# Three edits to the order of ScalarE's and VectorE's work in an encoder layer's attention: Lambda's exponential, the value weights' split, three top-k rounds

## The chip, the cores and the metric

The kernel runs on one core of a Trainium2 chip. The metric is the device time of one execution in microseconds. The engines that matter are TensorE (PE in the profile), VectorE (DVE), ScalarE (ACT), GpSimd (POOL) and the queue that issues loads (SP). Each works through its own list of instructions in order; they meet only at semaphores.

## The reference

One layer of a streaming encoder on 576 tokens (64 of a sample stream with 256 cached positions, 512 of a prompt), model width 1024. What the change touches is the token mixing:

```
lam = exp(sum(lam_q1*lam_k1)) - exp(sum(lam_q2*lam_k2)) + 0.8 - 0.6*exp(0)
h = modulate(rms_norm(x), shift, scale)
qa, ka, va, qi, ki, wi, qb, kb, vb, ga, gb = split(h @ w_in)      # q and k parts are rotated
A: score = relu(qi . ki) weighted by wi, summed over 8 heads; keep the top k keys of a query
   (80 of 320 keys for the sample, 128 for a prompt query); softmax attention over these
B: o = (softmax(q1 k1) - lam * softmax(q2 k2)) @ vb, normalised per head
```

After it come gates, output projections and a SwiGLU block, which the change leaves alone.

## The kernel before

Every matrix product is made of three 32-bit passes: a weight is split into a rounded part (`whi`, a copy by ScalarE, the function `hi`) and a rest (`wlo`, a subtraction by GpSimd, `lo`), and likewise the activations. A projected tile of 128 columns is 8 contraction steps, each of 3 passes in 2 halves: 24 pairs of matmuls (L1622). Tiles go in turn into two PSUM buffers `pj`, so a tile can start only when the tile two before it has been evacuated. There are three weight slots, so `hi` and `lo` of a weight wait for the tile three before it.

The order of the work is written out by hand in `schedule()`, one list of steps that every engine walks, each doing its part of a step:

* Rotary tiles. The first five (`ROPES[:N_KI]`) are the indexer's key tile ki and its query tiles qi 0 to 3. At a step ("end", c) ScalarE evacuates the tile (`rope_evac`, L818 to L821), VectorE rotates it (`turns_of`, L558 to L567). At ("split", c) ScalarE writes the rounded part (L834 or L837), VectorE the rest (L1299 or L1304). At ("hi", c) ScalarE rounds the weight three tiles ahead (L740), and GpSimd makes its rest (L1099). The first two tiles, ki and qi 0, are computed by TensorE before the list begins.
* Value weights, `wv_h` and `wv_l`, in eight parts of 128 x 648. `hi_v(k)` (ScalarE, L744) and `v_lo(k)` (VectorE, L1278) split part k. A step ("vsplit", k) stands behind the "end" of a rotary tile. Parts 0 to 3 are split ahead of the list. The split of qi 0 waits until all eight `wv_l` are written, since its destination overlies the raw value weights.
* Lambda. ScalarE takes the exponential of two dot products (L807) ahead of part 0, and VectorE makes lambda from it (L1282, L1283), ahead of the list as well. The first use of lambda is the combination of unit 0 (L1393). ScalarE's activation table is loaded in front of the first exponential (ACT_TABLE_LOAD, also L807).
* A step ("vload") stands behind the fifth rotary tile. There TensorE waits for the value weights and VectorE clears a part of the index score buffer `mb` (L1323, L1324).
* Values and index scores, for the token blocks t = 4, 3, 2, 0, 1: eight contraction steps of ("v", t) (L1706), evacuated by ScalarE (L893), index weights by VectorE (`wis`, L1340); then eight heads ("idx", t, h): logits on TensorE (L1928 to L1930), relu on ScalarE (L903), weighted sum on VectorE (L1347, L1350); then two top-k rounds (`max` L1361, `match_replace` L1362). The relu of a head waits for the sum of the head two before, TensorE's logits for the relu two before.
* Then the projections kb 0 and qb 0, three top-k rounds (`topk(3)`), and kb 1.
* Attention in 40 units u. TensorE computes the logits of two maps (`qk`, L1928 to L1930) and fills the rest of a period with parts of later projections; VectorE takes the extreme (`nmx`, L1374), ScalarE the two exponentials (L916), VectorE combines them one unit later (L1389 to L1395), TensorE transposes two units later (L1744), ScalarE copies (L926), and three units later comes the product with the values. The logits of unit u wait for the first exponential of unit u-1 to have read `lg`. The rotary splits of kb 1 and qb 1 stand in units 2 and 4; unit 5 is the first that needs qb 1. At the end of each of the first 20 units VectorE makes some further top-k rounds (three at the end of units 0, 1 and 3, one at the end of unit 2, and so on).

Of the kernel before, what the change touches and what calls it, by code (L numbers as in the profile page):

```python
# [24 lines left out]
ALU = mybir.AluOpType  # L25
ACT = mybir.ActivationFunctionType
# [90 lines left out]
def schedule():  # L117

    s = []
    def project(c, values=()):  # L120

        s.extend([("part", AT[c], 0, KC)] * (AT[c] >= N_FIRST) + [("end", AT[c])] + [("vsplit", k) for k in values])
        if ROPE_AT[c] < N_VEC:
            s.extend([("split", AT[c]), ("hi", AT[c])])

    for c, values in zip(ROPES[:N_KI], ((4, 5), (6, 7), (), (), ())):
        project(c, values)
    s += [("vload",)]
    rounds = [(t, r) for t in (4, 3, 2, 0) for r in range(ROUNDS[t])]

    def topk(k):
        nonlocal s, rounds
        s += [("topk",) + r for r in rounds[:k]]
        rounds = rounds[k:]

    for t in (4, 3, 2, 0, 1):
        s += [("v", t, KC // 2 if t == 3 else 0, KC)]
        if t == 4:
            s += [("vpart", 3, 0, KC // 2)]
        if t != 1:  # L140
            s += [("idx", t, h) for h in range(IH)] + [("idxmask", t)]
        topk(2)
    project(("kb", 0))
    project(("qb", 0))
    topk(3)
    project(("kb", 1))


    fill = {u: [] for u in range(NU + 3)}

    def spread(chunks, u, periods):

        stream = [(AT[c], k) for c in chunks for k in range(KC)]
        for i, (c, k) in enumerate(stream):
            fill[u + i * periods // len(stream)] += [("part", c, k, k + 1)] + ([("end", c)] if k == KC - 1 else [])

    spread(FILL_B, 0, 20)
    spread(FILL_A[:2], 20, 4)
    spread(FILL_A[2:-1], 24, NU + 3 - 24)
    split_in = {u: [] for u in range(NU + 3)}  # L160
    split_in[2] = [AT[("kb", 1)]]

    def split_period(c, u):

        name, j = CH[c]
        return min(u + 3, 5 * (4 * (name[1] == "a") + j) - 1 - (name == "ka"))

    for u in range(NU + 3):
        for x in fill[u]:
            if x[0] == "end" and CH[x[1]] in ROPE_AT:  # L170
                split_in[split_period(x[1], u)].append(x[1])

    share = [0] * (NU + 3)
    load = [sum(2.0 if CH[c] in KT_AT else 0.8 for c in split_in[u]) for u in range(20)]
    for _ in rounds:
        u = min(range(20), key=lambda u: load[u])
        share[u] += 1
        load[u] += 1.0
    turns = []
    for u in range(NU + 3):  # L180
        if u == 0:
            s += fill[0][:3]
            fill[0] = fill[0][3:]
        cut = (len(fill[u]) + 1) // 2
        if u < NU:
            s += [("qk", u)]
        if 0 < u <= NU:
            s += [("comb", u - 1)]
        if 1 < u < NU + 2:
            s += [("tr", u - 2, 0)]  # L190
        if u < NU:
            s += [("exp", u)]
        s += [("split", c) for c in split_in[u]]
        if u == 23:
            s += [("bscale",)]
            cut = len(fill[u])
            turns += [("otr", h, 4 + h) for h in range(4)]
        if u in (28, 33, 38):
            turns += [("otr", (u - 28) // 5, (u - 28) // 5)]
        for part, half in ((fill[u][:cut], 0), (fill[u][cut:], 1)):  # L200
            for x in part:
                s.append(x)
                if x[0] == "end":
                    s += turns
                    turns = []
            if half == 0:
                if u >= 3:
                    s += [("pv", u - 3)]
            elif 21 < u < NU + 2:
                s += [("tr", u - 2, 1)]  # L210
        if u > 21:
            s += [("hi", x[1]) for x in fill[u] if x[0] == "end"]
        if u == 22:
            s += [("bnorm",)]
        topk(share[u])
    assert not rounds and not turns
    c = AT[FILL_A[-1]]
    s += [("part", c, 0, KC // 2), ("otr", 3, 3), ("osplit", 0, 4), ("part", c, KC // 2, KC), ("take", 3), ("osplit", 4, 7),
          ("end", c), ("osplit", 7, 8), ("hi", c)]
    late = {x[1] for x in s if x[0] == "hi"}  # L220
    return [y for x in s for y in ([x, ("hi", x[1])] if x[0] == "end" and x[1] not in late else [x])]
# [7 lines left out]
def build(nc, a, o):  # L229
    with ExitStack() as ctx:  # L230
# [503 lines left out]
        def _(act):  # L734
# [68 lines left out]
                    modulate0(kc)  # L803
                modulated_hi(kc)
            hi(2)
            act.wait_ge(lam_dots, 1)
            act.activation(lam[:, 0:2], lam[:, 0:2], ACT.Exp).then_inc(lam_exp, 1)  # L807
            for k in range(4):
                hi_v(k)

            def rope_evac(c):
                n, r = tile_of[c], ROPE_AT[CH[c]]
# [61 lines left out]
            for s in SCHED:  # L874
# [6 lines left out]
                elif s[0] == "hi":  # L881
                    hi(s[1] + RING)
                elif s[0] == "osplit":
                    o_hi(s[1], s[2])
                elif s[0] == "split":
                    rope_split(s[1])
                elif s[0] == "vsplit":
                    hi_v(s[1])
                elif s[0] == "v":
                    t = s[1]  # L890
                    act.wait_ge(pj_full, full(tile_of[("v", t)]))
                    blk = 2 if t == 0 else 2 + t
                    act.activation(two(vt[:, blk, :]), pj[tile_of[("v", t)] % 2][:, :, 0:VH], ACT.Copy)\  # L893
                       .then_inc(pj_act, 1)
                    act.wait_ge(pj_act, taken(tile_of[("v", t)], "A"))
                    if t == 0:
                        act.dma_start(o["v_s"], vt[0:NS, 2, 0:VW]).then_inc(vs_out, 16)
                elif s[0] == "idx":
                    t = s[1]
                    act.wait_ge(ix_full, ix + 1)  # L900
                    if ix >= 2:
                        act.wait_ge(ix_acc, ix - 1)
                    act.activation(ee[:, 0, ix % 2, 0:NKEY[t]], lg[:, ix % 2, 0:NKEY[t]], ACT.Relu)\  # L903
                       .then_inc(ix_relu, 1)
                    ix += 1
                elif s[0] == "exp":
                    u = s[1]
                    g, t, diff = unit(u)
                    if u == 0:
                        act.wait_ge(ix_acc, 32)  # L910
                    if not diff:
                        act.wait_ge(lg_read, u + 1)
                    act.wait_ge(mx_ready, u + 1)
                    for m in range(2):
                        src = lg[:, m, 0:NKEY[t]] if diff else ee[:, u % 3, m, 0:NKEY[t]]
                        ins = act.activation(ee[:, u % 3, m, 0:NKEY[t]], src, ACT.Exp, bias=nmx[:, u, m:m + 1],  # L916
                                             scale=-1.0, accum_out=esum[:, u, m:m + 1])
                        if diff and m == 0:
                            ins.then_inc(lg_read, 1)
                    ins.then_inc(e_ready, 1)  # L920
                elif s[0] == "tr" and not (s[2] and s[1] < 20):
                    g, t, diff = unit(s[1])
                    act.wait_ge(tr_ready, sets + 1)
                    if sets >= 3:
                        act.wait_ge(pt_used, sets - 2)
                    act.activation(pt[:, sets % 3, 0:NBLK[t] * P], tb[:, 0:NBLK[t] * P], ACT.Copy)\  # L926
                       .then_inc(pt_ready, 1)
                    sets += 1
                elif s[0] == "pv" and 0 < s[1] < 20:
                    squares(s[1] - 1)  # L930
                elif s[0] == "bnorm":
                    squares(19)
                    act.wait_ge(osq_ready, 20)
                    act.activation(orms[:, :], osq[:, :], ACT.Sqrt, bias=eps[:, 0:1], scale=1.0 / P)\
                       .then_inc(on_rms, 1)
# [245 lines left out]
        def _(v):  # L1181
# [96 lines left out]
                v.tensor_tensor(wv_l[:, k, :], rawv[:, k % RAW_V, :], wv_h[:, k, :].bitcast(F32), ALU.subtract)\  # L1278
                 .then_inc(wv_lo, 1)

            v.wait_ge(lam_exp, 1)
            link(v.tensor_tensor(lam[:, 2:3], lam[:, 0:1], lam[:, 1:2], ALU.subtract))  # L1282
            link(v.tensor_scalar(lam[:, 2:3], lam[:, 2:3], -1.0, -LAM_INIT, ALU.mult, ALU.add))  # L1283
            for k in range(4):
                v_lo(k)
            v.wait_ge(trig_in, 32)

            def rope(c):
# [26 lines left out]
            for s in SCHED:  # L1315
# [3 lines left out]
                elif s[0] == "vsplit":  # L1319
                    v_lo(s[1])  # L1320
                elif s[0] == "vload":

                    link(v.memset(mb[:, MBOFF[1]:MBOFF[1] + NKEY[1]], 0.0))  # L1323
                    link(v.memset(mb[0:64, MBOFF[1] + 64:MBOFF[1] + P], FAR))  # L1324
# [710 lines left out]
```

## Time and profile before

| what | value |
| --- | --- |
| time, median of 3 runs | 1012.02 us (1008.28 to 1012.67) |
| profiled execution, its time | 1008.79 us |
| profiled execution, its span | 1006.6 us |
| mean granted TensorE clock | 0.986 |
| TensorE busy | 957.3 us, 95% of the span |
| VectorE busy | 438.3 us, 44% |
| ScalarE busy | 410.6 us, 41% |
| GpSimd busy | 365.2 us, 36% |

Times in the rows count from the start of the span. A timeline row gives start, duration, engine, line, operation and tiles, a count, and in brackets the idle time before it with what ended that. Rows that stand for several instructions give the count as x4. Busy shares are averages over stages with different limits, so the rows below are read stage by stage.

### The profile page before, as it was taken

Reading aid. Unit: us, or ns where it says so; the run is one execution under the profiler, and the core shown is the slowest. Engines: PE = TensorE matmul, PEld = TensorE weight load, DVE = VectorE, ACT = ScalarE, POOL = GpSimd, SP = SyncE. Lnnn points to the kernel's source line nnn. Section 1 sums busy time; section 2 is a strip of 40 time slices with the busy share of each in tenths; the row PEclk is TensorE's granted clock in tenths of the full one; section 3 lists DMA queues with packets and bytes.
Section 4 is the critical chain, followed back from the end, with each engine's and each line's share of the span. In section 5 each row is a group of like instructions: output and inputs, shape, how many; then the busy total and the mean of one; then the engine's idle time right before and its main releaser. Section 6 shows DMA issues by size and latency. Waiting matters only on the chain. (4 is left out here: it accounts for less than half of the span.)

```text
span 1006.6 us, 17736 instructions
## 1 busy us (share of the span) xinstructions
PE 957.3 (95%) x7104; PEld 909.8 (90%) x7104; DVE 438.3 (44%) x875; ACT 410.6 (41%) x767; POOL 365.2 (36%) x174
## 2 busy tenths in 40 slices
PE   4899999999999999999999899999999999999995
PEld 1698899999998999988888799999999999999995
DVE  5767559988875323433101753333333332000005
ACT  4755335465555555443333832222222222222221
POOL 2031017355443231144443044444444442444440
PEclk9999999999999999999999899999999999999998
DMA  9831031333131014357855032222222212222212
GB/s 365 310 103 48 7 111 67 101 105 104 55 119 55 29 48 147 131 195 277 295 196 191 1 105 85 83 85 72 78 88 75 83 63 86 87 88 87 76 40 95
DMA packets 35600, 111.61 MB, mean 111 GB/s; under 512 B 4240, under 2 KB 9360, under 8 KB 35280
## 3 DMA queue, kind: packets, MB, share of 16 engines
q1 hardware_dynamic: 31152, 102.48, 29.4%
q10 hardware_dynamic: 4112, 6.93, 1.8%
q0 software_dynamic: 272, 1.31, 0.3%
q8 instruction: 45, 0.74, 0.3%
q14 instruction: 19, 0.16, 0.1%
HBM read 100.38 MB, written 10.32 MB: 110 GB/s over the span
## 5 line engine op out<-in xcount | busy, mean ns | idle before, releaser
L1099 POOL TENSOR_TENSOR wlo<-raw,whi 128x1024 fp32r<-128x1024 f32 x52 | 128.8, 2478 | 239.3 <-ACT whi L740 229.9
L1154 POOL TENSOR_TENSOR wlo<-raw,whi 128x1024 fp32r<-128x1024 f32 x41 | 104.6, 2554 | 151.2 <-ACT whi L1062 151.2
L1866 PE MATMUL pj<-hh,wlo 128*128 128x288 f32 (+1 forms) x640 | 137.3, 296 | 0.0
L1866 PE MATMUL pj<-hh,whi 128*128 128x288 f32 (+1 forms) x640 | 137.1, 295 | 0.0
L1866 PE MATMUL pj<-hl,whi 128*128 128x288 f32 (+1 forms) x640 | 136.8, 295 | 0.0
L1622 PE MATMUL pj<-hh,whi 128*128 128x288 f32 x544 | 124.4, 310 | 5.4 <-ACT zs L821 2.4
L1622 PE MATMUL pj<-hh,wlo 128*128 128x288 f32 x544 | 117.4, 297 | 0.0
L1622 PE MATMUL pj<-hl,whi 128*128 128x288 f32 x544 | 116.8, 297 | 0.0
L1866 PEld LDWEIGHTS pj<-hh,wlo 128*128 128x128 f32 x640 | 103.4, 189 | 0.0
L1866 PEld LDWEIGHTS pj<-hh,whi 128*128 128x128 f32 x640 | 102.9, 188 | 0.0
L1866 PEld LDWEIGHTS pj<-hl,whi 128*128 128x128 f32 x640 | 102.8, 188 | 0.0
L1622 PEld LDWEIGHTS pj<-hh,whi 128*128 128x128 f32 x544 | 87.1, 192 | 8.2 <-issue 4.1
L1622 PEld LDWEIGHTS pj<-hh,wlo 128*128 128x128 f32 x544 | 88.1, 190 | 0.0
L1622 PEld LDWEIGHTS pj<-hl,whi 128*128 128x128 f32 x544 | 88.0, 190 | 0.0
L1169 POOL TENSOR_TENSOR dlo<-rawd,dhi 128x1408 fp32r<-128x1408 f32 x16 | 51.4, 3215 | 82.1 <-ACT dhi L1046 82.1
L1062 ACT ACTIVATE whi<-raw 128x1024 fp32r<-128x1024 f32 x39 | 41.0, 1052 | 65.7 <-PE pj L1866 65.2
L1905 PE MATMUL pj<-fh,dhi 128*128 128x288 f32 x308 | 66.3, 296 | 0.3 <-issue 0.3
L1905 PE MATMUL pj<-fh,dlo 128*128 128x288 f32 x308 | 66.2, 296 | 0.0
L1905 PE MATMUL pj<-fl,dhi 128*128 128x288 f32 x308 | 66.2, 296 | 0.0
L1539 DVE TENSOR_TENSOR ft<-pj,rstd 128x576 f32<-128x576 f32 x21 | 15.9, 757 | 114.5 <-PE pj L1866 112.0
L1560 DVE RECIPROCAL rstd<-rms 128x288 f32<-128x288 f32 x2 | 3.9, 1954 | 133.6 <-ACT rms L982 133.6
L1046 ACT ACTIVATE dhi<-rawd 128x1408 fp32r<-128x1408 f32 x16 | 22.1, 1379 | 91.5 <-PE pj L1905 91.5
(224 smaller groups left out, 1998.6 us busy)
## 6 DMA issues: line engine op xcount, KB each, us to landing
raw<-in_w_s SPq DMA_DIRECT2D x94, 512.0 KB, 3.5
rawa<-in_w_ada SPq DMA_DIRECT2D x32, 512.0 KB, 6.2
rawd<-in_w_d SPq DMA_DIRECT2D x16, 704.0 KB, 4.1
raw<-in_w_ada SPq DMA_DIRECT2D x16, 512.0 KB, 10.3
g_raw<-gz ACTq DMA_DIRECT2D x16, 288.0 KB, 2.1
gate<-g_raw SPq DMA_DIRECT2D x8, 576.0 KB, 3.9
rawv<-in_w_v SPq DMA_DIRECT2D x8, 324.0 KB, 4.8
xt<-in_xT SPq DMA_DIRECT2D x2, 1152.0 KB, 7.1
```

Source lines behind the costliest of these rows:

```text
L1046: act.activation(dhi[k][:, :], rawd[:, k, :], ACT.Copy).then_inc(w_hi, 1)
L1062: act.activation(whi[:, slot(c), :], raw[:, raw_slot(c), :], ACT.Copy).then_inc(w_hi, 1)
L1099: pool.tensor_tensor(rest, raw_of(c), whole.bitcast(F32), ALU.subtract).then_inc(w_lo, 1)
L1154: pool.tensor_tensor(wlo[:, slot(c), :], raw[:, raw_slot(c), :], whi[:, slot(c), :].bitcast(F32), ALU.subtract).then_inc(w_lo, 1)
L1169: pool.tensor_tensor(dlo[k][:, :], rawd[:, k, :], dhi[k][:, :].bitcast(F32), ALU.subtract)\
L1539: v.tensor_tensor(two(ft[:, :]), pj_view(n + 1), two(rstd2[:, :]), ALU.mult)
L1560: v.reciprocal(rstd3[:, c0:c1], rms3[:, c0:c1]).then_inc(rstd_ready, 1)
L1622: ins = mm(pj[tile % 2][:, h, 0:HALF], w[:, slot(c), b:b + P], x[:, kc, h * HALF:(h + 1) * HALF], start=(kc == first and w is whi and x is ...
L1866: ins = mm(pj[tile % 2][:, h, 0:HALF + 2 * h], w[:, slot(C_GU + q), b:b + P], x[h][:, kc, :], start=(kc == 0 and w is whi and x is hh2), s ...
L1905: ins = mm(pj[tile % 2][:, h, 0:HALF], w[k][:, b * P:(b + 1) * P], x[:, kc, h * HALF:(h + 1) * HALF], start=(kc == 0 and w is dhi and x is ...
```

## The change

Lambda's exponential and the two operations that make lambda move from the front of the list to the step ("vload"), in front of VectorE's two memsets there. Of the value weights only part 0 is split ahead of the list; parts 1, 2, 3 stand behind the evacuation of ki (before: 4, 5) and parts 4 to 7 behind that of qi 0 (before: 6, 7). The three top-k rounds between qb 0 and kb 1 move into unit 0, behind the extreme of its logits, in front of the rounds that stand at the end of unit 0. The number of rounds in every unit's own share stays as it was.

```diff
-    for c, values in zip(ROPES[:N_KI], ((4, 5), (6, 7), (), (), ())):
+    for c, values in zip(ROPES[:N_KI], ((1, 2, 3), (4, 5, 6, 7), (), (), ())):
         project(c, values)
     s += [("vload",)]
...
     project(("qb", 0))
-    topk(3)
     project(("kb", 1))
...
+    first, rounds = rounds[:3], rounds[3:]
     share = [0] * (NU + 3)
...
+    rounds = first + rounds
...
         if u < NU:
             s += [("exp", u)]
+        if u == 0:
+            topk(3)
         s += [("split", c) for c in split_in[u]]
...
             hi(2)
-            act.wait_ge(lam_dots, 1)
-            act.activation(lam[:, 0:2], lam[:, 0:2], ACT.Exp).then_inc(lam_exp, 1)
-            for k in range(4):
-                hi_v(k)
+            hi_v(0)
...
+                elif s[0] == "vload":
+                    act.wait_ge(lam_dots, 1)
+                    act.activation(lam[:, 0:2], lam[:, 0:2], ACT.Exp).then_inc(lam_exp, 1)
...
-            v.wait_ge(lam_exp, 1)
-            link(v.tensor_tensor(lam[:, 2:3], lam[:, 0:1], lam[:, 1:2], ALU.subtract))
-            link(v.tensor_scalar(lam[:, 2:3], lam[:, 2:3], -1.0, -LAM_INIT, ALU.mult, ALU.add))
-            for k in range(4):
-                v_lo(k)
+            v_lo(0)
             v.wait_ge(trig_in, 32)
...
                 elif s[0] == "vload":
+                    v.wait_ge(lam_exp, 1)
+                    link(v.tensor_tensor(lam[:, 2:3], lam[:, 0:1], lam[:, 1:2], ALU.subtract))
+                    link(v.tensor_scalar(lam[:, 2:3], lam[:, 2:3], -1.0, -LAM_INIT, ALU.mult, ALU.add))
```

## Rows read from the trace of the kernel before

**Rows 1.** The page's first part: busy us, share of the span, instructions
```profile
PE 957.3 (95%) x7104; PEld 909.8 (90%) x7104; DVE 438.3 (44%) x875; ACT 410.6 (41%) x767; POOL 365.2 (36%) x174
```
**Rows 2.** TensorE's timeline, 48 to 66 us
```profile
48.68 0.50 PE L1622 MATMUL pj<-hh,whi 128*128 128x288 f32 x2 [2.42 <-ACT zs L821]
...
57.58 0.53 PE L1622 MATMUL pj<-hh,whi 128*128 128x288 f32 x2 [0.85 <-POOL wlo L1099]
...
65.37 0.53 PE L1622 MATMUL pj<-hh,whi 128*128 128x288 f32 x2 [1.15 <-POOL wlo L1099]
```
**Rows 3.** TensorE's waits, 90 to 260 us: us in total, times, longest
```profile
PE lg L1928 <- ACT ee L916: 2.4, 2, 1.7
```
**Rows 4.** ScalarE's timeline, 42 to 62 us
```profile
42.66 1.28 ACT L807 ACT_TABLE_LOAD   x1
43.95 0.21 ACT L807 ACTIVATE lam<-lam 128x2 f32<-128x2 f32 x1
44.06 2.63 ACT L744 ACTIVATE wv_h<-rawv 128x648 fp32r<-128x648 f32 x4
46.59 0.63 ACT L818 ACTIVATE z<-pj 128x576 f32<-128x576 f32 x1
...
61.18 0.69 ACT L837 ACTIVATE qi_h<-ro 128x576 fp32r<-128x576 f32 x1 [3.81 <-DVE wv_l L1278]
```
**Rows 5.** VectorE's timeline, 44 to 49 us
```profile
44.19 1.01 DVE L1282 TENSOR_TENSOR lam<-lam 128x1 f32<-128x1 f32 x1 [1.61 <-ACT lam L807]
...
45.42 3.06 DVE L1278 TENSOR_TENSOR wv_l<-rawv,wv_h 128x648 fp32r<-128x648 f32 x4
```
**Rows 6.** GpSimd's timeline, 42 to 85 us
```profile
42.78 2.40 POOL L1099 TENSOR_TENSOR wlo<-raw,whi 128x1024 fp32r<-128x1024 f32 x1 [18.70 <-ACT whi L740]
...
81.76 2.40 POOL L1099 TENSOR_TENSOR wlo<-raw,whi 128x1024 fp32r<-128x1024 f32 x1 [3.88 <-issue]
```
**Rows 7.** TensorE by windows of 1 us: busy, granted clock, DMA, GB/s
```profile
50.00:51.00 1.00, 1.00 (x6) 0.50 1.23 284
...
160.00:161.00 1.00, 1.00 (x6) 0.50 0.00 0
```
**Rows 8.** ScalarE's timeline, 81 to 84 us
```profile
81.65 0.71 ACT L893 ACTIVATE vt<-pj 128x648 f32<-128x648 f32 x1
83.49 1.23 ACT L903 ACTIVATE ee<-lg 128x512 f32<-128x512 f32 x2 [1.12 <-PE lg L1930]
```
**Rows 9.** VectorE's timeline, 82 to 85 us
```profile
82.47 1.72 DVE L1340 TENSOR_SCALAR wis<-vt 128x8 f32<-128x8 f32 x1 [0.68 <-ACT vt L893]
84.23 0.49 DVE L1347 TENSOR_SCALAR mb<-ee,wis 128x512 f32<-128x512 f32 x1
```
**Rows 10.** VectorE's timeline, 150 to 163 us
```profile
150.41 0.76 DVE L1304 SCALAR_TENSOR_TENSOR q<-ro,q 128x576 fp32r<-128x576 f32 x1 [0.76 <-ACT q L837]
...
155.90 1.22 DVE L1374 TENSOR_REDUCE nmx<-lg 128x2 f32<-128x1024 f32 x1
...
162.30 0.96 DVE L1374 TENSOR_REDUCE nmx<-lg 128x2 f32<-128x768 f32 x1
```
**Rows 11.** TensorE's timeline, the logits of units 0, 1 and 2
```profile
152.73 0.40 PE L1930 MATMUL lg<-kz,q 128*128 128x512 f32 x1
...
158.04 0.44 PE L1928 MATMUL lg<-kz,q 128*128 128x384 f32 x1 [1.74 <-ACT ee L916]
...
165.59 0.28 PE L1928 MATMUL lg<-kz,q 128*128 128x256 f32 x1
```
**Rows 12.** ScalarE's timeline, the first exponential of unit 1
```profile
163.29 0.58 ACT L916 ACTIVATE ee<-lg,nmx 128x384 f32<-128x384 f32 x1 [4.63 <-DVE nmx L1374]
```
**Rows 13.** VectorE's timeline, 171 to 187 us
```profile
171.89 5.59 DVE L1299 SCALAR_TENSOR_TENSOR kz<-ro,hmask,kz 128x832 fp32r<-128x832 f32 x2 [0.69 <-ACT kz L834]
...
186.74 0.76 DVE L1304 SCALAR_TENSOR_TENSOR q<-ro,q 128x576 fp32r<-128x576 f32 x1 [1.00 <-ACT q L837]
```
**Rows 14.** TensorE's timeline, the logits of unit 5
```profile
187.65 0.47 PE L1928 MATMUL lg<-kz,q 128*128 128x512 f32 x1 [0.98 <-DVE q L1304]
```

## The prediction

> **What bounds the kernel now.** I read the page's busy shares first: TensorE is busy for 95% of the span [rows 1], so an edit elsewhere counts only as far as it removes or makes a gap on TensorE, or changes its clock. So I went next to TensorE's own gaps in the stretch that the change touches, 40 to 260 us. There are three early ones: 2.42 us until ScalarE has evacuated ki, then 0.85 and 1.15 us until GpSimd has the rest of a weight [rows 2]. From 90 to 260 us the largest are 2.4 us in two waits for exponentials, 1.7 of them at one place [rows 3]. Then I followed the other engines' timelines around each of these gaps. The first gap also costs clock: behind it the granted clock is 0.50, that is 1.2 instead of 2.4 GHz, and it is again behind the one of 1.7 us [rows 7]. The tile that starts at 48.68 runs until 57.58 - 0.85 = 56.73, 8.05 us; the next, from 57.58 to 65.37 - 1.15 = 64.22, takes 6.64 [rows 2]. One such drop costs 1.4 us of TensorE, and a pair of matmuls takes 6.64/24 = 0.27 us (the last one's tail included).
>
> **Part 1, lambda and the value weights around the first tiles.** What is removed in front of the evacuation of ki on ScalarE is the table load, 1.28 us, the exponential, 0.21 us, and three of the four rounded parts, 3 x 2.63/4 = 2.0 us [rows 4]. But the tile must be full. TensorE ends ki and qi 0 at 48.68 - 2.42 = 46.26, and the last nine pairs are qi 0's, so ki is full at 46.26 - 9 x 0.27 = 43.9. ScalarE is through with part 0 at about 42.66 + 0.7 = 43.4. The evacuation therefore starts at 43.9 instead of 46.59 [rows 4], 2.7 us earlier. TensorE was released 48.68 - 46.59 = 2.1 us after that start, now at 46.0, before it needs it. The 2.42 us gap goes, and the clock drop behind it.
>
> TensorE does not keep all of that, since it waits next for the weight rests. That chain is evacuation of ki, its rotation on VectorE, its split, the weight's copy on ScalarE, the rest on GpSimd; all of it follows the evacuation and comes 2.7 us earlier (only one part of `v_lo` stands in front of the rotation, and it is done by 43.4 + 0.8 = 44.2; the three parts behind it, 2.3 us, are over before the copy of ki's halves is). The tile of 57.58 starts at about 54.9; TensorE has been waiting since 46.26 + 6.6 = 52.9, a gap of 2.0 us, perhaps with a drop behind it that the next wait covers. The next link has a new load: behind the rotation of qi 0 there are now four parts of `v_lo` instead of two, 2 x 3.06/4 = 1.5 us more [rows 5], and the split of qi 0 waited just for these, 3.81 us [rows 4]. So the split comes at 61.18 - 2.7 + 1.5 = 60.0, and with it the weight of the tile at 65.37, which starts at 64.2. The shift is now 1.2 us. From there the loop of evacuation, rotation, split and weight copy runs at its old pace, and TensorE enters the values 1.2 us earlier. The issue of the last value part's load also hangs on the first `v_lo` and comes earlier; the queue behind it on SP is the cached values and three weights, and all gain.
>
> **Part 2, lambda at "vload".** Here ScalarE's table load and exponential, 1.28 + 0.21 = 1.5 us [rows 4], stand in front of the evacuation of the first value tile, which was at 81.65 with no idle time before it [rows 8]. It moves to 81.65 - 1.2 + 1.5 = 81.95, and behind it queue the relus; the first began at 83.49 because it waited for TensorE [rows 8], and that absorbs most. VectorE waits for the exponential until 80.4 + 1.5 = 81.9. The first lambda operation took 1.01 us for one element per partition and ended at 45.20, when GpSimd's subtraction of 42.78 + 2.40 ended [rows 5, 6]: it is held up by GpSimd. The same happens at 82.47, where `wis` takes 1.72 us until the subtraction of 81.76 + 2.40 = 84.16 is over [rows 6, 9]. After the change that subtraction lies at 80.6 to 83.0, and now lambda's operation is the one held, until 83.0. Behind it come lambda's second operation, two memsets and a free `wis`, together about 0.8 us, so the first weighted sum is at 83.8 where it was at 84.23 [rows 9]. VectorE paces the heads of the first two blocks, so of 1.2 us about **0.4 us** is left as TensorE's gain. The bounds: 1.2 us if the relus or TensorE pace it and lambda is free; nothing, if a drop of the clock (1.4 us) falls into the value products, where no wait covers it.
>
> The Trainium skill says more of the table load ("ScalarE: Activation LUTs", What ACT_TABLE_LOAD costs): 1283 ns and a drain of about 1380 ns, some 2.66 us for each switch. The trace agrees with the first only: the exponential stands 0.01 us behind the end of the 1.28 us load [rows 4], with no drain between. By the page's sum the first weighted sum would come 1.4 us later, the gain of 0.4 would be a loss of 1.0, and the forecast 1.4 us higher.
>
> **Part 3, the three rounds.** They lay between the end of qb 0's split, 150.41 + 0.76 = 151.17, and unit 0's extreme at 155.90 with its memset 0.2 before, 4.5 us of VectorE [rows 10]. The logits of unit 0 were there at 152.73 + 0.40 = 153.13 [rows 11]. Now VectorE finds nothing to do from 151.17 until 153.2, and takes the extreme at 153.45 instead of 155.90. TensorE's logits of unit 1 started 158.04 - 155.90 = 2.14 us after that; now they are free at 155.6, and TensorE comes at 158.04 - 1.74 = 156.30. The gap of 1.74 us is gone [rows 11], and so is the drop behind it [rows 7], which I take at the 1.4 of the first.
>
> But the work has only changed places. The rounds follow behind the extreme, then come unit 0's own three, and the extreme of unit 1 moves from 162.30 by as much as VectorE idled, **2.1 us**, to 164.4 [rows 10]. Its exponential goes from 163.29 to 165.4 and has read the logits 0.6 us later [rows 12]. TensorE, which came to unit 2 at 165.59 without a wait [rows 11], comes at 165.59 - 1.74 - 1.4 = 162.45 and waits until 166.1, 3.65 us. With the drop that I expect behind such a gap it is 0.5 + 1.4 = 1.9 us later than before, for this part alone.
>
> Whether this matters is settled at unit 5, where TensorE waited 0.98 us for VectorE's rest of qb 1 [rows 14]. Between 151 and 187 us VectorE idles only before the rests of kb 1 and qb 1, 0.69 and 1.00 us [rows 13], and both times it waits for a copy by ScalarE that stands behind an exponential that itself waited for VectorE's extreme. So the whole stretch is one chain led by VectorE, and its 2.1 us of new idle time arrive at unit 5 undiminished. TensorE's own 1.9 us lie under that. From there on TensorE leads again and VectorE's work is the same as before: a loss of 2.1 us.
>
> **Sum.** 2.1 - 0.4 = +1.7 us. The profiled execution took 1008.79 us (span 1006.6), which makes 1010.5 on it; it lies 3.2 us below the median of the runs, 1012.02, and on that I forecast 1013.7 us. Less than 0.5% (5 us) is about what a measurement of this kernel can't tell from no change.
>
> **Rivals.**
>
> *The gaps really go* (faster). TensorE leads in units 1 to 5, so that it keeps 1.74 + 1.4 us there, and keeps the whole 2.7 us at the start: 5.8 us less, 1006.2. For it speaks that TensorE is 95% busy and all the gaps named are real [rows 1, 2, 11]. Against it: the order of VectorE's rounds has no spare time in it until unit 5 [rows 13, 14]. It needs 2 us of slack that I haven't seen. Chance 0.13, three quarters of it over 0.5%.
>
> *Lambda is hidden* (same sign, smaller). The first part keeps its 1.2 us, and the rounds cost 2.1: +0.9, 1012.9. For it: the relu's 1.12 us of waiting [rows 8]. Against it: the sum on VectorE is held by GpSimd in either kernel [rows 9]. Chance 0.2.
>
> *The longer gap costs more clock* (slower). The gap at unit 2 is twice that at unit 1. If the clock stays down twice as long, 2.8 us instead of 1.4, TensorE is 3.3 us late and no longer under VectorE's 2.1: the sum is +2.9, 1014.9. It decides from the point where the drops behind unit 2 cost more than 1.6 us. To pass 0.5% it needs three lengths, 4.2 us, and one more, uncovered, behind the wait at unit 5: 0.5 + 4.2 + 1.4 - 0.4 = +5.7, 1017.7. For it: 1.74 us idle was already followed by a drop [rows 7, 11]. Against it: the one drop in the rows ended by itself under full load [rows 2, 7]. Chance 0.17, half of it over 0.5%.
>
> **How the numbers follow.** The forecast itself has 0.5. Faster by over 0.5%: 0.75 x 0.13 = 0.1. Slower by over 0.5%: half of 0.17, rounded up to 0.1. Within 0.5%: 0.8. The range takes in the hidden lambda, the clock's first step, and that the runs of before spread over 4.4 us and the profiled one lies at their low end: 1008.5 to 1017.5; left out are most of the first rival and the end of the last.
>
> **What would show it.** Right: ki evacuated at about 43.9, no gap on TensorE at 46.3, a gap of some 2 us at 53 on GpSimd's rest, the tile of 65.37 at about 64.2; the table load near 80.5; the first weighted sum at about 83.8; no wait at the logits of unit 1, one of 3 to 4 us at those of unit 2; the logits of unit 5 at about 187.65 + 1.7 = 189.4, still waiting for VectorE. Wrong: a shift beyond 2 us at the first weighted sum, a wait under 2 us at unit 2, or logits of unit 5 before 187. The prediction is also wrong if something far behind, at the change to the output projections, moves by more than the 1.7 us that reach it.

## The result, and the profile after

The changed kernel takes 1012.38 us (median of 18 runs, 1010.97 to 1014.50), the kernel before, in as many runs beside it, 1010.52 us (1008.28 to 1012.67). The ratio is 1.0023, 95% interval 1.0016 to 1.0030: 2.3 us slower (1.6 to 3.0), clear of zero and within the 0.5% of "no change". (The two medians alone differ by 1.9 us. Here and below a difference in time is the ratio times the median of before.) The forecast was +1.7 us. It read 1013.7 because it started from three runs of before, whose median was 1.5 us above that of the 18.

The profiled execution has a span of 1009.8 us, 3.2 more than that of before. All engines are busy as long as they were, within 1 us:

```profile
PE 956.9 (95%) x7104; PEld 909.6 (90%) x7104; DVE 438.5 (43%) x875; ACT 411.5 (41%) x767; POOL 365.5 (36%) x174
```

The front, ScalarE's timeline (start, duration, engine, line, operation, and in brackets the idle time in front):

```profile
43.80 0.65 ACT L818 ACTIVATE z<-pj 128x576 f32<-128x576 f32 x1 [0.61 <-PE pj L1624]
...
59.90 0.69 ACT L837 ACTIVATE qi_h<-ro 128x576 fp32r<-128x576 f32 x1 [3.99 <-DVE wv_l L1281]
...
80.36 1.28 ACT L891 ACT_TABLE_LOAD   x1
81.66 0.20 ACT L891 ACTIVATE lam<-lam 128x2 f32<-128x2 f32 x1
81.89 0.72 ACT L896 ACTIVATE vt<-pj 128x648 f32<-128x648 f32 x1
```

ScalarE now waits for TensorE's ki tile and evacuates it at 43.80 (forecast 43.9, before 46.59 [rows 4]). The split of qi 0 still waits for the value weights' rests, and comes 1.28 us earlier. On TensorE:

```profile
54.80 0.53 PE L1624 MATMUL pj<-hh,whi 128*128 128x288 f32 x2 [2.39 <-POOL wlo L1102]
...
64.09 0.53 PE L1624 MATMUL pj<-hh,whi 128*128 128x288 f32 x2 [1.13 <-POOL wlo L1102]
...
165.61 0.58 PE L1930 MATMUL lg<-kz,q 128*128 128x256 f32 x1 [3.93 <-ACT ee L919]
...
189.24 0.47 PE L1930 MATMUL lg<-kz,q 128*128 128x512 f32 x1 [0.74 <-DVE q L1303]
```

The 2.42 us gap of [rows 2] is gone, the next has grown from 0.85 to 2.39, and the tile of 65.37 starts at 64.09. In the units the 1.74 us wait of unit 1 [rows 11] is gone and unit 2 waits 3.93. Unit 5 starts at 189.24 where it was at 187.65 [rows 14]: +1.59. VectorE shows why:

```profile
81.90 1.00 DVE L1322 TENSOR_TENSOR lam<-lam 128x1 f32<-128x1 f32 x1 [1.71 <-ACT lam L891]
...
83.77 0.49 DVE L1349 TENSOR_SCALAR mb<-ee,wis 128x512 f32<-128x512 f32 x1
...
152.74 0.17 DVE L1375 MEMSET lg<- 64x128 f32 x1 [2.04 <-PE lg L1932]
...
163.89 0.96 DVE L1376 TENSOR_REDUCE nmx<-lg 128x2 f32<-128x768 f32 x1
...
173.48 5.58 DVE L1298 SCALAR_TENSOR_TENSOR kz<-ro,hmask,kz 128x832 fp32r<-128x832 f32 x2 [0.69 <-ACT kz L834]
...
188.33 0.76 DVE L1303 SCALAR_TENSOR_TENSOR q<-ro,q 128x576 fp32r<-128x576 f32 x1 [1.01 <-ACT q L837]
```

and GpSimd's subtraction beside lambda's, which is over at 82.89:

```profile
80.48 2.41 POOL L1102 TENSOR_TENSOR wlo<-raw,whi 128x1024 fp32r<-128x1024 f32 x1 [3.89 <-issue]
```

The reader is to see four things. Lambda's one-column subtraction takes 1.00 us, until 82.90, where GpSimd's is over. The first weighted sum comes at 83.77, 0.46 before 84.23 [rows 9]. VectorE then idles 2.04 us in front of unit 0's extreme. And from there to unit 5 it never has slack: its only two waits are those of [rows 13], 0.69 and 1.01 us, with everything between them 1.59 later.

The other 1.6 us of the span's 3.2 lie elsewhere. ScalarE's weight copies and TensorE's waits stay 1.6 to 1.7 us late until 315 us. Then both kernels wait for the same operation:

```profile
317.95 2.12 PE L1680 MATMUL pj<-ident,ob 128*128 128x128 f32 x10 [1.72 <-DVE oT L1311]
```

and by windows of 1 us (length, TensorE busy, granted clock, DMA, GB/s) the clock falls behind it to 0.50 in the changed kernel:

```profile
318.00:319.00 1.00, 1.00 (x6) 0.64 0.00 0
319.00:320.00 1.00, 1.00 (x6) 0.50 0.00 0
320.00:321.00 1.00, 1.00 (x7) 0.50 0.00 0
```

while in the kernel before the same 1.76 us wait, at 316.34, is followed by full clock:

```profile
318.00:319.00 1.00, 1.00 (x11) 1.00 0.00 0
```

Of the profiled pair, then, 1.6 us are the change and 1.5 a fall of the clock behind a wait that both have: the next logits start at 322.77 where they started at 319.70, 3.07 later. The experiments' profiles show such falls in some and not in others.

### The profile page after: what moved, and what is told of

The parts are those of the page before. It is cut to its first block and busy times, and to the rows that moved or that the text cites. A ratio compares the mean times of both kernels' runs of the same rounds, so it can differ in the third digit from the quotient of the medians.

```text
span 1009.8 us, 17735 instructions
## 1 busy us (share of the span) xinstructions
PE 956.9 (95%) x7104; PEld 909.6 (90%) x7104; DVE 438.5 (43%) x875; ACT 411.5 (41%) x767; POOL 365.5 (36%) x174
```

## The experiments

Profiles start with an offset of up to 0.9 us that has nothing to do with an edit. ScalarE's third weight copy stands before every edit here; it starts at 41.59 in the kernel before and at 42.24, 41.44, 42.46, 41.26, 42.14, 41.32, 41.14, 41.03 in the eight runs, in the order told. Below, "aligned" means that this difference is taken off. For the changed kernel it is -0.07, so unit 5 is at +1.66 aligned. That the method holds is seen where the front is left alone: the first weighted sums of those four runs lie at 84.23 or 84.24 aligned, and at 84.23 in the kernel before. "Unit 5" is the start of its logits on TensorE.

**The rounds alone.** The kernel before with the third part of the diff and nothing else.

```diff
     project(("qb", 0))
-    topk(3)
...
+        if u == 0:
+            topk(3)
```

> The kernel before with part 3 alone: the three top-k rounds go behind unit 0's extreme, everything in front of the units stays. My theory (VectorE leads from qb 0's split to unit 5, so its new idle time arrives undiminished): VectorE idles 2.0 to 2.1 us before unit 0's memset, TensorE loses the 1.74 us wait at unit 1 and gets one of 3.6 to 4.0 us at unit 2, the logits of unit 5 come at 187.65 + 2.1 = 189.75, and the time is 2.1 us longer, up to 3.6 if one more drop of the clock falls in later by chance. The rival that TensorE leads in these units: it keeps the 1.74 us and the 1.4 us of clock, logits of unit 5 at 184 to 186, 3.1 us faster.

Measured: 1012.63 us against 1010.78, ratio 1.0018 (1.0007 to 1.0028), +1.8 us. Unit 5 at 190.39, aligned 189.74: +2.09.

```profile
166.80 0.58 PE L1931 MATMUL lg<-kz,q 128*128 128x256 f32 x1 [3.93 <-ACT ee L919]
...
190.39 0.47 PE L1931 MATMUL lg<-kz,q 128*128 128x512 f32 x1 [0.94 <-DVE q L1307]
```

VectorE leads: the loss at unit 5 is its idle time and not TensorE's balance of waits.

**The front alone.** The first two parts without the third.

> The kernel before with parts 1 and 2 alone: value weights and lambda moved, the rounds where they were. Theory: the front gives 0.4 to 0.5 us and no more, so the first weighted sum is at 83.8, the logits of unit 5 at 187.65 - 0.5 = 187.15, and the time is 0.5 us shorter (within 0.5% of no change, in a range of plus or minus 1.5 for chance drops of the clock). Rival, that the front keeps the 2.7 us won at the first evacuation: 185.0 for unit 5. The measured change should be the sum of this run and the one with the rounds alone, -0.5 + 2.1 = 1.6.

Measured: 1010.81 us against 1010.78, ratio 1.0001 (0.9991 to 1.0012). First weighted sum at 83.70, unit 5 at 187.03; aligned 83.85 and 187.18: -0.38 and -0.47.

```profile
187.03 0.47 PE L1927 MATMUL lg<-kz,q 128*128 128x512 f32 x1 [0.98 <-DVE q L1300]
```

The profile shows the half microsecond; the timing can't tell it from nothing. The timings of the two halves (+1.8 and 0.0) and of the whole (+2.3) agree only within their intervals. In the profiles the two halves add up: -0.47 + 2.09 = 1.62 at unit 5, where the whole change has 1.66.

**The value weights alone.** Lambda stays in front.

```diff
+            act.wait_ge(lam_dots, 1)
+            act.activation(lam[:, 0:2], lam[:, 0:2], ACT.Exp).then_inc(lam_exp, 1)
             hi_v(0)
...
-                elif s[0] == "vload":
-                    act.wait_ge(lam_dots, 1)
-                    act.activation(lam[:, 0:2], lam[:, 0:2], ACT.Exp).then_inc(lam_exp, 1)
```

(shown against the changed kernel's front; VectorE's two operations go back in the same way)

> The kernel before with the value weights' split moved, but lambda's exponential and its table load left in front of part 0. Theory: the evacuation of ki starts when ScalarE is through with table load, exponential and part 0, at 44.8 instead of 43.8, 1.8 us earlier than before; two more parts behind qi 0's rotation take 1.5 us of it; nothing is paid at the step behind the fifth rotary tile. So the first weighted sum comes 0.3 us earlier than before, at 83.9, and the time is 0.3 us shorter: nearly as good as with lambda moved, because moving lambda only carries its 1.5 us from one place of the chain to another. Rival, that lambda's move is what gains: without it the gain is gone, the first weighted sum at 84.2 or later.

Measured: 1010.43 us against 1010.78, ratio 0.9994 (0.9985 to 1.0004). First weighted sum at 84.67, unit 5 at 188.12; aligned 83.80 and 187.25: -0.43 and -0.40, where with lambda moved it was -0.38 and -0.47. So moving lambda to where the diff puts it bought nothing: 1.5 us left one link of the chain and entered another.

**Lambda behind the last value tile.** The value weights as in the change, lambda in the step ("v", 1).

```diff
                 elif s[0] == "v":
...
+                    if t == 1:
+                        act.wait_ge(lam_dots, 1)
+                        act.activation(lam[:, 0:2], lam[:, 0:2], ACT.Exp).then_inc(lam_exp, 1)
```

> The kernel before with the value weights' split moved and lambda (exponential, table load and VectorE's two operations) put behind the last value tile, ('v', 1), where ScalarE and VectorE both idle for 3.6 us or more; the rounds stay in their old place. Theory: the gain of 1.28 us at qi 0's split is then no longer paid back in front of the index scores. VectorE's wis is held by GpSimd until about 82.9, so the first weighted sum comes at 83.0, 1.2 us earlier than before, and the time is 1.1 us shorter (0.9 to 1.2). Rival, that something else than lambda takes the 1.28 us (GpSimd's hold, the pace of the heads): the first weighted sum at 83.7 as in the changed kernel and only 0.5 us gained.

Measured: 1009.48 us against 1010.78, ratio 0.9988 (0.9977 to 1.0000), -1.2 us. ScalarE's part came out as expected, but in the profiled execution the first weighted sum was at 83.97, aligned 84.30. TensorE was late. Behind its wait of 2.26 us at 54.58 the clock stayed full, the tile was over sooner, and the next wait grew to 2.76 us; it is behind this one, in the last rotary tile, that the clock fell to half. From 67 us on it was full again, but up to the index scores there was no further wait to cover the loss, and ScalarE and VectorE waited for the first index logits.

```profile
54.58 0.53 PE L1622 MATMUL pj<-hh,whi 128*128 128x288 f32 x2 [2.26 <-POOL wlo L1099]
...
63.85 0.85 PE L1622 MATMUL pj<-hh,whi 128*128 128x288 f32 x2 [2.76 <-POOL wlo L1099]
```

A window of 1 us behind it, and then ScalarE's timeline:

```profile
64.00:65.00 1.00, 1.00 (x5) 0.50 0.26 66
```

```profile
80.12 0.71 ACT L890 ACTIVATE vt<-pj 128x648 f32<-128x648 f32 x1
83.27 1.23 ACT L903 ACTIVATE ee<-lg 128x512 f32<-128x512 f32 x2 [2.43 <-PE lg L1930]
```

In this profile unit 5 is at 187.47, aligned 187.80, +0.15. It leaves the question open, and the timing's interval reaches to zero; the run "five later and lambda behind the last value tile" below has the same front with the fall elsewhere and settles it for the first weighted sum.

**Three rounds later.** The kernel before, but the three rounds are not made in unit 0; they go to the units with the least to do, from unit 5 on, while units 0 to 4 keep 3, 3, 1, 3, 2.

```diff
     project(("qb", 0))
-    topk(3)
...
+    early = (3, 3, 1, 3, 2)
     for _ in rounds:
-        u = min(range(20), key=lambda u: load[u])
+        u = min((u for u in range(20) if u >= len(early) or share[u] < early[u]), key=lambda u: load[u])
```

> The kernel before, but the three top-k rounds between qb 0 and kb 1 are not made in unit 0: they go into the shares of units 14, 17 and 18, where VectorE has slack; units 0 to 4 keep their own 3, 3, 1, 3, 2. VectorE idles the same 2.0 us in front of unit 0's extreme as in the changed kernel, but has 4.5 us less to do until unit 5. If VectorE leads the chain to unit 5, its rest of qb 1 comes 4.5 - 2.1 = 2.4 us earlier, the waits at units 1 and 2 vanish, and the logits of unit 5 start at 185.3 (against 187.65), 2.4 us less time, 1.0 if a drop of the clock (1.4 us) falls behind the wait that is left at unit 5. If instead the idle time in front of unit 0 is what costs, whatever follows it, unit 5 stays 2 us late.

Measured: 1007.12 us against 1010.37, ratio 0.9970 (0.9957 to 0.9984), -3.0 us. Unit 5 at 183.87, aligned 183.32: -4.33, and not the -2.4 expected. The same 2.04 us of idle time stands in front of unit 0's extreme, and now costs little: TensorE comes to unit 5 without a wait. What is left is one of 1.16 us in unit 3, for VectorE's combination at 168.59, which takes 2.65 us beside the first of GpSimd's subtractions below.

```profile
153.78 0.17 DVE L1373 MEMSET lg<- 64x128 f32 x1 [2.04 <-PE lg L1930]
...
168.59 2.65 DVE L1395 SCALAR_TENSOR_TENSOR ee<-ee,nlr 128x384 f32<-128x384 f32 x1
171.17 2.07 DVE L1299 SCALAR_TENSOR_TENSOR kz<-ro,hmask,kz 128x832 fp32r<-128x832 f32 x2
...
182.57 0.76 DVE L1304 SCALAR_TENSOR_TENSOR q<-ro,q 128x576 fp32r<-128x576 f32 x1 [1.00 <-ACT q L837]
```

```profile
171.30 0.55 PE L1744 MATMUL tb<-ident,ee 128*128 128x128 f32 x3 [1.16 <-DVE ee L1395]
```

Two sizes were off, in opposite directions. The rounds behind keep their order, so unit 1 now makes three of the wide rounds (512 columns) and the threshold that closes them: the extremes of units 1 and 2 are at -2.9 and -1.4 aligned, so that costs 1.5 us. But the split of kb 1 shrinks from 5.59 us [rows 13] to 2.07, because it now falls between GpSimd's two weight subtractions and not on both. GpSimd's timeline in this run, in which the split (171.17 to 173.24) meets almost none of it:

```profile
168.44 2.40 POOL L1099 TENSOR_TENSOR wlo<-raw,whi 128x1024 fp32r<-128x1024 f32 x1
173.19 2.39 POOL L1099 TENSOR_TENSOR wlo<-raw,whi 128x1024 fp32r<-128x1024 f32 x1 [2.36 <-issue]
```

and in the changed kernel, whose split (173.48 to 179.06) meets both:

```profile
172.32 2.73 POOL L1102 TENSOR_TENSOR wlo<-raw,whi 128x1024 fp32r<-128x1024 f32 x1
175.64 2.54 POOL L1102 TENSOR_TENSOR wlo<-raw,whi 128x1024 fp32r<-128x1024 f32 x1 [0.59 <-issue]
```

That the time fell by 3.0 us and not by 4.3 has its place in the trace as well: at unit 20 TensorE waits 1.41 us, where it waited 0.29 us in the kernel before (at 291.58).

```profile
288.92 0.47 PE L1928 MATMUL lg<-kz,q 128*128 128x512 f32 x1 [1.41 <-DVE q L1304]
```

**Five rounds later.** As before, with `early = (2, 2, 1, 3, 2)`.

> As the last one, and units 0 and 1 make two rounds instead of three: five rounds leave the stretch up to unit 5 (4.5 + 1.5 + 1.25 us of VectorE against 2.1 idle). Theory: VectorE is then 5.1 us earlier, TensorE leads all the way, the waits at units 1, 4 and 5 (1.74, 0.69, 0.98) and the drop behind the first (1.4) are all gone: logits of unit 5 at 187.65 - 4.8 = 182.9 and the time 4.8 us shorter. It can't gain more there, since TensorE has no more idle time. Rival, that VectorE is full from unit 5 to unit 19 as well: the five rounds come back as waits there and the gain at unit 20 is smaller than at unit 5.

Measured: 1005.90 us against 1010.37, ratio 0.9958 (0.9945 to 0.9972), -4.2 us. Unit 5 at 182.09, aligned 182.36: -5.3 (expected -4.8), with a wait of 0.17 left there. The expectation had the fall behind unit 1's wait at 1.4 us; it cost more: from unit 1's logits to unit 2's TensorE took 165.59 - 158.04 = 7.55 us in the kernel before and 161.78 - 155.94 = 5.84 here, 1.7 less. The rival is right in part: the wait at unit 20 has grown here too.

```profile
182.09 0.47 PE L1928 MATMUL lg<-kz,q 128*128 128x512 f32 x1 [0.17 <-DVE q L1304]
...
287.78 0.47 PE L1928 MATMUL lg<-kz,q 128*128 128x512 f32 x1 [1.45 <-DVE q L1304]
```

About 1.2 us come back there, 5.3 - 1.2 = 4.1, and that is what was timed.

**Five later and lambda behind the last value tile.** The two together.

> Five rounds later, with the value weights' split of the change and lambda behind the last value tile. Theory: the two gains add, 4.8 + 1.1 = 5.9 us less than before, with 1.4 less where a drop of the clock falls into the value products. The median of the runs at 1010.8 - 5.5 = 1005.3, a ratio of 0.9945.

Measured: 1004.31 us against 1010.37, ratio 0.9946 (0.9933 to 0.9960), -5.5 us, the best of all kernels here. The number is the expected one, the way to it is not: unit 5 is at 180.70, aligned 181.15, 6.5 us earlier, and the wait of 1.44 us at unit 20 gives 1.15 back, where the expectation had 5.9 less an allowance for the clock. The first weighted sum is at 82.56, aligned 83.01, where the expectation for the late lambda had 83.0: the fall of the clock lies in the tile that starts at 54.41 and is covered by the wait behind it this time (0.71 on average over 55 to 60 us, full clock from 60 on), and the full 1.2 us arrives there.

```profile
79.99 0.71 ACT L890 ACTIVATE vt<-pj 128x648 f32<-128x648 f32 x1
81.82 1.23 ACT L903 ACTIVATE ee<-lg 128x512 f32<-128x512 f32 x2 [1.12 <-PE lg L1930]
```

**One round in front, two behind.** One of the three rounds stays in front of kb 1.

```diff
     project(("qb", 0))
-    topk(3)
+    topk(1)
...
+        if u == 0:
+            topk(2)
```

> The kernel before, but of the three rounds one stays in front of kb 1 (1.5 us, inside the 2.0 us in which VectorE would wait for unit 0's logits) and two go behind unit 0's extreme. Theory: VectorE idles only 0.5 us, so the extreme of unit 1 comes 0.5 us late (162.8), unit 5 0.5 us late (188.15), and the time is 0.5 us longer, against 2.1 with all three moved: the price of the change is VectorE's idle time and nothing else. TensorE waits 2.1 us at unit 2. Rival, that it is the wait at unit 2 with its drop of the clock which costs: 1.5 us or more longer, since a wait of 2.1 us is still followed by a drop.

Measured: 1010.23 us against 1010.37, ratio 0.9998 (0.9988 to 1.0009). Unit 5 at 187.72, aligned 188.28: +0.63. VectorE idled 0.70 us and not the 0.5 expected.

```profile
152.75 0.17 DVE L1377 MEMSET lg<- 64x128 f32 x1 [0.70 <-PE lg L1934]
```

and on TensorE:

```profile
164.09 0.39 PE L1932 MATMUL lg<-kz,q 128*128 128x256 f32 x1 [2.48 <-ACT ee L920]
...
187.72 0.47 PE L1932 MATMUL lg<-kz,q 128*128 128x512 f32 x1 [0.99 <-DVE q L1308]
```

TensorE waited 2.48 us at unit 2 and its clock fell behind it (0.66 on average over 165 to 170), and yet the price is 0.6, and the timing (at most +0.9) excludes the rival's 1.5. What is paid is VectorE's idle time.

## Why the prediction was right

*What bounds.* Right: TensorE is busy 95% of either span, and what changed were its waits.

*The first tiles.* Right, each start within 0.1 us: evacuation at 43.8 (43.9), the tile of 57.58 at 54.80 (54.9), the tile of 65.37 at 64.09 (64.2), and of 2.7 us won there 1.3 left once two more `v_lo` stood in front of qi 0's split. The gap in front of 54.80 was 2.39 us and not 2.0, because the tile before it, which now follows without a wait, took 52.41 - 46.27 = 6.1 us and not 6.6. The run without lambda's move and the one with it differ by 0.05 us at the first weighted sum.

*Lambda at "vload".* Right: table load at 80.36, subtraction held until GpSimd was through, weighted sum at 83.77 (83.8). The load ends 0.02 us before the exponential starts, much as in [rows 4]. The drain that the Trainium skill adds ("ScalarE: Activation LUTs", What ACT_TABLE_LOAD costs) isn't in this trace; by the prediction's estimate from that page's figure, the gain would have been a loss of 1.0 us. The last but one run, with lambda later, shows what the place cost: 0.8 us at the first weighted sum (83.01 against 83.84, aligned).

*The three rounds.* Right in kind and size: 2.04 us idle (2.1), extreme of unit 1 at 163.89 with the front's 0.5 in it, unit 5 at 189.24 (189.4), still waiting for VectorE; alone +2.09 (2.1). That it was one chain led by VectorE is shown from both sides: with 0.70 us of idle time 0.6 is lost, with five rounds taken out behind it, the same 2.04 us leaves a wait of 0.17 us.

*Its smaller terms.* I took the wait at unit 2 as 3.65 us with a fall of 1.4; it was 3.93, and the granted clock (by windows of 1 us, columns as above) stayed low about twice as long, from 164.7 to 171.5. The wait was longer because TensorE was there sooner: the fall that went with unit 1's wait had cost 1.7 us and not 1.4.

```profile
165.00:166.00 1.00, 0.39 (x2) 0.50 0.00 0
...
170.00:171.00 1.00, 1.00 (x6) 0.50 0.00 0
171.00:172.00 1.00, 1.00 (x7) 0.74 0.43 170
```

From unit 2 to its arrival at unit 5 TensorE took 188.50 - 165.61 = 22.9 us; before it was 187.65 - 0.98 - 165.59 = 21.1, of which 0.69 were a wait. So the fall cost 2.5 us, more than the 1.6 from which the third rival was to decide, and that rival still did not happen. Its threshold was wrong: it left out the 0.69 and 0.98 us that TensorE had spent waiting at units 4 and 5. Late by 0.5, it had 2.1 + 0.98 + 0.69 - 0.5 = 3.3 us to lose before it led. The wait at unit 5 shrank only from 0.98 to 0.74.

*The rivals.* "The gaps really go" is what happens in the units when the rounds go later: it needed slack on VectorE, and taking three or five rounds out made it. Its other half, that the 2.7 us won at ki are kept, happened in no run. "Lambda is hidden" is what happens when lambda goes later.

*The sum.* +1.7 forecast, +1.66 at unit 5, +2.3 (1.6 to 3.0) timed. The prediction called itself wrong if the change to the output projections moved by more than the 1.7 us. In the profiled pair it moved by 3.05, from 538.44 to 541.49; what came on top is the fall at 318 us, which the prediction didn't have and which doesn't come out of its chain. Such a fall is no mark of the changed kernel: it is missing in the kernel before, in the run of the rounds alone and in that of the late lambda alone, and present in the changed kernel and the other experiments, with waits of 1.70 to 1.76 us in all of them. Whether the change makes it more frequent isn't settled; the timing leaves at most 1.3 us for that.

## What to carry to other kernels

Moving work behind the operation that a waiting engine needs removes that wait and makes the next one longer, unless the mover has slack before the next meeting point; count its idle time between the two, not the wait. Here the cure was to take work out of the stretch, into units whose engine has room, and to put a one-off operation where both its engines idle rather than where the list happens to have a step for it. And when a rival's threshold is worked out, the waits that the other engine already has in the stretch belong to it.

## What the runs showed of the hardware

A wait of TensorE of 1.7 us is followed by half clock in some executions and by full clock in others of nearly the same program (the rows at 318 us above), at 1.5 us a time; with a wait of 3.93 us came some 7 us of half clock, where 2.42 and 1.74 us gave some 3. A wait of 2.26 us was once followed by no fall at all (at 54.58 in the run with lambda behind the last value tile). The 18 runs of one kernel spread over 3.5 us, those of the other over 4.4; how much of that is such falls isn't shown (the run of 1014.50 us had a mean granted clock of 0.986, one of 1011.85 us had 0.984). A half microsecond is to be read in an aligned trace and not in times.

GpSimd's subtraction holds up VectorE's subtractions and scaled sums from SBUF (and `wis` in [rows 9]) until it is over: two operations that take 2.07 us by themselves took 5.58 when two subtractions crossed them. VectorE's `max` and `match_replace` ran at their usual 0.69 and 0.68 us beside such subtractions, and the reduction from PSUM at its usual 0.96 us for 768 columns (with the three rounds later, at 159.93, inside the subtraction of 158.69 to 161.09). In the same run the two operations came 1.3 us earlier, missed all but 0.05 us of the two subtractions next to them, and were 3.5 us shorter, but the combination in front of them was held by the first and took 2.65 us.
